# Updating the attention state one chunk at a time, between the halves of a gate product

**Profiler page.** How to read it: one execution, slowest core, us unless ns; L and a number is a source line. 1 busy time by engine, 2 the same in 40 slices (tenths; PEclk the granted TensorE clock), 3 DMA queues, 4 the chain that set the end, 5 groups by cost and what they waited for, 6 DMA issues and landing times. The chain is left out here.

```text
span 2636.1 us, 41788 instructions
## 1 busy us (share of the span) xinstructions
PE 2503.9 (95%) x14459; PEld 2011.4 (76%) x14460; DVE 1501.5 (57%) x1470; ACT 1205.6 (46%) x1210; POOL 330.6 (13%) x378
## 2 busy tenths in 40 slices
PE   7999999999999989974999999999999999999993
PEld 5987777898888878973678776777777886778773
DVE  5211333332333234243789886788877897778884
ACT  6312334221112021032567665666655775667664
POOL 0000000000000000044112121212121221112110
PEclk8999999999999999965999999999999999999997
DMA  4134232323422213174599987998976997989986
GB/s 116 33 48 64 65 68 65 68 49 42 55 48 81 96 64 127 34 257 178 182 321 381 379 290 270 314 380 288 381 265 242 376 381 270 313 299 371 381 289 211
DMA packets 257660, 536.51 MB, mean 204 GB/s; under 512 B 26624, under 2 KB 74368, under 8 KB 256496
## 3 DMA queue, kind: packets, MB, share of 16 engines
q1 hardware_dynamic: 235552, 485.08, 55.5%
q0 software_dynamic: 20880, 46.15, 6.6%
q10 hardware_dynamic: 1152, 4.19, 0.4%
HBM read 492.72 MB, written 42.63 MB: 203 GB/s over the span
## 5 line engine op out<-in xcount | busy, mean ns | idle before, releaser
L1717 DVE TENSOR_TENSOR m_w_lo<-raw,m_w_hi 128x2048 fp32r<-128x2048 f32 x384 | 874.7, 2289 | 255.1 <-ACT m_w_hi L1621 240.2
L1621 ACT CAST m_w_hi<-raw 128x2048 fp32r<-128x2048 f32 x384 | 731.8, 1907 | 447.7 <-PE m_lin L1856 227.5
L106 PE MATMUL c_bank<-h_hi_r,ring_hi 128*128 128x512 f32 x640 | 252.0, 394 | 0.9 <-PEq L337 0.9
L108 PE MATMUL c_bank<-h_lo_r,ring_hi 128*128 128x512 f32 x640 | 249.4, 390 | 0.0
L109 PE MATMUL c_bank<-h_hi_r,ring_raw_r 128*128 128x512 f32 x640 | 249.2, 389 | 0.0
L137 ACT CAST ring_hi<-ring_raw 128x2048 fp32r<-128x2048 f32 x44 | 83.9, 1908 | 315.9 <-DMA ring_raw<-in_w_in 132.4
L141 DVE TENSOR_TENSOR ring_raw_r<-ring_raw,ring_hi 128x2048 fp32r<-128x2048 f32 x44 | 100.6, 2287 | 192.2 <-ACT ring_hi L137 192.2
L1852 PE MATMUL m_gate<-m_w_hi,m_x_hi 128*128 128x512 f32 x512 | 209.9, 410 | 0.0
L1852 PE MATMUL m_y<-m_w_hi,m_a_hi 128*128 128x512 f32 x512 | 205.2, 401 | 1.5 <-DVE m_a_lo L1769 1.5
L1856 PE MATMUL m_gate<-m_w_hi,m_x_lo 128*128 128x512 f32 x512 | 201.7, 394 | 0.0
L1854 PE MATMUL m_gate<-m_w_lo,m_x_hi 128*128 128x512 f32 x512 | 201.1, 393 | 0.0
(11 more groups left out here) (306 smaller groups left out, 4585.6 us busy)
## 6 DMA issues: line engine op xcount, KB each, us to landing
raw<-in_w_gate_up SPq DMA_DIRECT2D x512, 512.0 KB
raw<-in_w_down SPq DMA_DIRECT2D x256, 512.0 KB
ring_raw<-in_w_in SPq DMA_DIRECT2D x32, 1024.0 KB, 9.4
gates<-work POOLq DMA_DIRECT2D x32, 256.0 KB, 3.0
work<-gates SPq DMA_DIRECT2D x8, 1024.0 KB, 7.0
v<-in_x SPq DMA_DIRECT2D x8, 512.0 KB, 10.3
ring_raw<-in_w_branch_b SPq DMA_DIRECT2D x4, 1024.0 KB, 5.3
ring_raw<-in_w_branch_a SPq DMA_DIRECT2D x4, 1024.0 KB, 5.2
```

Source lines behind the costliest of these rows:

```text
L106: pe.matmul(out, left_hi(k), right_hi(k), start=first and k == kts[0], stop=False, skip_group_check=True)
L108: pe.matmul(out, left_hi(k), right_lo(k), start=False, stop=False, skip_group_check=True)
L1621: act.copy(w_hi[:, p % WS].rearrange("p k b n -> p (k b n)"), raw[:, raw_slot(m)].rearrange("p k b n -> p (k b n)")).then_inc(signals.whi, 1)
L1717: dve.tensor_tensor(w_lo[:, p % WS].rearrange("p k b n -> p (k b n)"), raw[:, raw_slot(m)].rearrange("p k b n -> p (k b n)"), f32(w_hi[:, ...
```

**Starting point.**

| | before |
|---|---|
| time, median of 3 | 2636.78 us (2629.36 to 2637.79) |
| the profiled execution | 2637.79 us, span 2636.1 us |
| TensorE (PE) busy | 2503.9 us, 95% of the span |
| VectorE (DVE) busy | 1501.5 us, 57% |
| ScalarE (ACT) busy | 1205.6 us, 46% |

**Computes.**

```python
scores = jnp.einsum("bnihd,bnjhd->bnhij", q_dec, k_inv)      # masked to the causal half
o_intra = jnp.einsum("bnhij,bnjhv->bnihv", scores, vf)
chunk_update = jnp.einsum("bnjhd,bnjhv->nbhdv", k_tail, vf)
chunk_decay = jnp.exp(b_last).transpose(1, 0, 2, 3)

def step(state, inp):
    dec, upd = inp
    return dec[..., None] * state + upd, state

_, state_in = lax.scan(step, state0, (chunk_decay, chunk_update))
o_inter = jnp.einsum("bnihd,nbhdv->bnihv", q_dec, state_in)
return (o_intra + o_inter).reshape(B, S, H, DV).astype(v.dtype)
```

**Modification.** The updates of both chunks go through the same two PSUM banks, 4 and 5, one chunk after the other. The update of the first chunk is issued after the first half of the second gate product, that of the second chunk after its second half, and waits for the states of the first chunk. The scores of a tile wait no longer for the states of the tile before, but for the mask and for the copy of the turned keys of that tile.

```diff
-        p_scores, p_turn, p_out, p_gate = banks[0], banks[1], banks[2:4], banks[6:8]
-        p_up = (banks[4:6], banks[0:2])
+        p_scores, p_turn, p_out, p_up, p_gate = banks[0], banks[1], banks[2:4], banks[4:6], banks[6:8]
...
                     for h in range(HEADS):
-                        dve.wait_ge(updated, 2 * HEADS * i + (4 if h < 2 else 8))
+                        dve.wait_ge(updated, 2 * HEADS * i + HEADS * ch + (2 if h < 2 else 4))
...
-                                                 in1=p_up[ch][h // 2][:, head_cols(h)],
+                                                 in1=p_up[h // 2][:, head_cols(h)],
...
                 if i:
-                    pe.wait_ge(stated, 2 * HEADS * i)
+                    pe.wait_ge(masked, i)
+                    pe.wait_ge(k_moved, i)
...
-            def update(i):
-
+            def update(i, ch):
                 pe.wait_ge(k_moved, i + 1)
-                pe.wait_ge(masked, i + 1)
-                if i:
-                    pe.wait_ge(stated, 2 * HEADS * i)
+                if i or ch:
+                    pe.wait_ge(stated, 2 * HEADS * i + HEADS * ch)
+                rows = slice(ch * CHUNK, (ch + 1) * CHUNK)
                 for h in range(HEADS):
-                    for ch in range(2):
-                        rows = slice(ch * CHUNK, (ch + 1) * CHUNK)
-                        pe.matmul(p_up[ch][h // 2][:, head_cols(h)], k_tok[rows, h],
-                                  v[rows, i, h * DV:(h + 1) * DV], start=True, stop=True).then_inc(updated, 1)
+                    pe.matmul(p_up[h // 2][:, head_cols(h)], k_tok[rows, h], v[rows, i, h * DV:(h + 1) * DV],
+                              start=True, stop=True).then_inc(updated, 1)
...
-                def gate_product(r):
+                def gate_product(r, kts=range(KT)):
                     m = 4 * i + r
-                    if m >= 2:
+                    if m >= 2 and kts[0] == 0:
                         pe.wait_ge(gate_done, m - 1)
-                    channel_product(pe, ring, n, p_gate[m % 2][:, :], x_hi, x_lo, r).then_inc(ready, 1)
+                    mm = channel_product(pe, ring, n, p_gate[m % 2][:, :], x_hi, x_lo, r, kts=kts,
+                                         first=kts[0] == 0, last=kts[-1] == KT - 1)
+                    if kts[-1] == KT - 1:
+                        mm.then_inc(ready, 1)
 
                 gate_product(0)
                 score(i)
-                gate_product(1)
-                update(i)
+                gate_product(1, range(0, KT // 2))
+                update(i, 0)
+                gate_product(1, range(KT // 2, KT))
+                update(i, 1)
                 gate_product(2)
                 output(i)
                 gate_product(3)
```

**Predicted.** TensorE was taken to bound the attention stage; +15.4 us for lost row-half overlap and +1.6 us for the cut gate product, 17.0 on 2636.8, gave 2653.8 us. Predicted 2653 us, range 2643 to 2660.

**Effect.** The kernel now needs 0.75% more time.

| | before | after |
|---|---|---|
| time, median | 2635.97 us (4 runs, 2629.36 to 2637.79) | 2655.01 us (4 runs, 2650.69 to 2656.99) |
| ratio | | 1.0075, 95% interval 1.0053 to 1.0096 |
| span of the profiled execution | 2636.1 us | 2647.3 us |

The kernel became slower by 19.0 us; the forecast was 2653 us. The profiled execution of the change took 2649.01 us, less than any of the four timed ones.

A forecast was written before the change was run, and what follows sets the result against it.

The forecast's parts named there:

- What bounds the stage: Attention stage: TensorE sets the pace, busy all 31.00 us against VectorE's 10.30; earlier scores and free banks remove no later wait.
- VectorE's new task of finishing the first chunk's states in time: Later tiles: second update waits for four state operations, 1.74 us, behind 2.6 us of half a gate product; no stall.
- The price of the update: State update on TensorE: row-half overlap lost, 0.24 us an instruction, 3.86 us a tile, +1.93; +15.4 us over eight tiles.
- The 0.35 us: TensorE: a matmul pair of the same width on all 128 rows takes 0.70 us to its end, 0.35 each.
- The passages between dense and plain float32 work: Gate product on TensorE, cut once more by the update: about +0.2 us a tile, +1.6 us.
- The first tile: First tile of the attention stage: the 4.9 us wait stays, as the state operations stand behind the same mask on VectorE.
- The sum: Whole kernel: 2636.8 + 17.0 = 2653.8 us, since everything behind the stage needs TensorE's result; 2653 us predicted.

The follow-up runs named there:

- the pair with the small addition: Kernel before and changed kernel, both with three expert-stage counters per tile held at zero or above before waits: 2634.24 us and 2655.23 us.

**Why the prediction was right.**

**The main cause.** The kernel took 19.0 us more (2635.97 to 2655.01 us, ratio 1.0075, 1.0053 to 1.0096) because the update of the state costs TensorE 3.84 us a tile instead of 1.93. Before, matmuls on rows 0 to 63 and on rows 64 to 127 of the array alternated and ran two at a time; the change puts all four matmuls of a chunk, which use the same row half, together and dense work between the two chunks. Four runs show it. They carry a small addition far behind the stage, with which alone the kernel before took 2634.24 us (2634.35 without it) and the same 30.20 us a tile. With the cut of the gate product kept but the row halves alternating, eight instructions of the update took 1.06 us, against 1.92 in the changed kernel, and a tile 30.58 us against 32.38. With the cut undone but the chunks still apart, a tile kept 32.35 us. With the order of the chunks alone put into the kernel before, the update grew from 1.93 to 2.90 us and the kernel from 2634.24 to 2646.74 us. With that order and successive matmuls in different PSUM banks, the update still took 2.89 us, so the banks are not the cause. The Trainium skill, in "TensorEngine Tiling (Array Packing)", section "Theoretical Speedup", gives a factor of up to 2 for contraction sizes of 64 or less; this trace agrees, with 3.84 / 1.93 = 1.99.

**What bounds the stage.** The prediction held that TensorE sets the pace, so that earlier scores and free PSUM banks bring nothing. In the later tiles it was busy 31.00 of 31 us before and 33.00 of 33 after. VectorE's new task of finishing the first chunk's states in time ended 2 us before the second update began.

**The price of the update.** The estimate was 0.24 us an instruction and 1.93 us more a tile. Measured: 1.92 us for eight instructions, 1.91 us more a tile. The 0.35 us that the prediction read for an instruction on all 128 rows counts the pair to its last end, and so bears out only the direction; the 0.24 us came from doubling 0.12.

**The passages between dense and plain float32 work.** The estimate was 0.2 us a tile, and the tile grew by 2.18 - 1.91 = 0.27 us. The size was nearly right, but the name was wrong: the prediction put it down to the gate product being cut, while with that cut undone, and the update still in two pieces, a tile was 2.15 us longer than before, nearly the same. What it pays for is that the update stands in two pieces. The step into a piece is 0.31 us and the first step behind one 0.34 us, against 0.23 us between dense matmuls. The Trainium skill says in "TensorEngine Tiling (Array Packing)", section "Key Properties", that a change of the tiling mode drains the engine; the longer steps at both ends of a piece agree in direction.

**The first tile.** The prediction kept the wait of 4.9 us and gave this tile the same loss as the others. The tile grew by 2.4 us (37.18 to 39.55 us), hardly more than a later one, but that is luck, as two misses nearly cancel. The wait was 3.9 us, 1.0 us less, on the states rather than on the mask. And the granted clock, which the prediction left out, fell once TensorE had stood idle, before and after the change, but after it on more work. The kernel before, then the changed one:

```profile
256.00:262.00 6.00, 1.31 (x6) 0.75 (x4) 0.61 (x1) 2.39 (x2) 0.56 (x1) 0.80 0.82 148
262.00:268.00 6.00, 5.77 (x24) 4.45 (x25) 2.89 (x6) 0.00 (x0) 0.00 (x0) 0.63 0.13 44
268.00:274.00 6.00, 6.00 (x30) 3.98 (x28) 1.61 (x2) 0.60 (x1) 0.54 (x1) 1.00 0.01 5
```

```profile
256.00:262.00 6.00, 3.19 (x13) 2.18 (x12) 1.26 (x3) 2.40 (x2) 0.56 (x1) 1.00 0.72 141
262.00:268.00 6.00, 4.86 (x13) 3.51 (x14) 3.20 (x4) 0.00 (x0) 0.00 (x0) 0.67 0.10 38
268.00:274.00 6.00, 6.00 (x22) 4.78 (x21) 0.00 (x0) 0.00 (x0) 0.00 (x0) 0.76 0.00 0
```

In each row the first pair is TensorE's busy time, and the third number from the end its granted clock. What the clock lacks to 1.00 comes to 3.4 us in both (my estimate from the rows: 6 x 0.20 + 6 x 0.37 before, 6 x 0.33 + 6 x 0.24 after). But before the change 1.2 us of it fell in the stretch from 256 to 262 us, at whose end TensorE stood idle. So the shorter wait gave back 1.0 us, and the clock took about 1.2. In the pair with the small addition the tile grew by 1.8 us (37.66 to 39.44 us).

The wait has a cause that the prediction did not see. VectorE applies the first mask only when the load of the norm weight `g_gla` has landed, for which it stood 11.4 us before and 11.1 us after, though it uses that weight only on the output of the tile:

```profile
DVE work L656 <- DMA work<-in_g_gla: 11.4, 1, 11.4
DVE work L655 <- DMA work<-in_g_gla: 11.1, 1, 11.1
```

No run moved that wait. What was tested is the place of the updates: with the first behind the whole second gate product and the second behind the third, TensorE waited for nothing, the granted clock stayed at 1.00 from 256 to 268 us, and the first tile took 32.35 us instead of 39.44.

**The sum.** Forecast were 17.0 us. The stage grew by 17.6 us in one profiled pair and by 17.0 us in the pair with the small addition; the medians of these pairs differ by 19.0 us (interval from 14 to 25) and 21.0 us. What lies between stage and median is not placed.

**What to carry to other kernels.**

Before matmuls with 64 contraction rows are reordered, look at which row half each uses: in order of heads with alternating halves, sixteen instructions took 1.93 us, grouped by half in one piece 2.90, and in two pieces 3.84. The page hides it, as TensorE reads 95% busy both times; it shows in the time of a group, to the start of what follows, over its count (0.12 against 0.24 us). And freeing buffers or relaxing waits on an engine that was busy throughout bought nothing here; the one wait worth removing was in the first tile, where the granted clock fell behind it too.

**What the runs showed of the hardware that was not expected.**

Two groups on different row halves, one straight after the other, still overlap at their boundary: with four matmuls of the first chunk and then four of the second, sixteen instructions took 2.90 us, the time of twelve at 0.24 us each instead of sixteen. Four instructions at a time were under way from about 326.9 us, against two just before; that is 0.95 us after this update began at 325.95, while a chunk's matmuls alone take 1.92 us. So the second chunk's matmuls began when the first chunk's were half done. The overlap did not depend on the PSUM banks: with the order of heads changed so that successive matmuls went to different banks it was 2.89 us.

The Trainium skill describes in "TensorE: Matmul & The Clock Gate", section "The mechanism", that weight loads overlap with matmuls in flight where the row groups differ, and that matmuls start in strict order. Loads did overlap with matmuls here, within one row half too (busy for 0.07 of the 0.10 us from 326.65 us, where only the first chunk runs). By strict order the second chunk's first matmul could start only with the first chunk's last instruction, and fifteen steps, an estimate of 3.6 us, would have been left. The measured 2.90 us decides against it for this case.
